# Decay tiles of a state-space scan from a full-height selector, and z projection tiles placed among the short convolution tiles

### What does this kernel compute?

```python
def _segsum(a):  # out[i, j] = sum_{k=j+1}^{i} a_k for i >= j, -inf above
...
da = (dt * a).reshape(b, nc, CHUNK, G, J).transpose(0, 3, 4, 1, 2)
acs = jnp.cumsum(da, axis=-1)
...
lm = jnp.exp(_segsum(da))
cb = jnp.einsum('bclgn,bcsgn->bgcls', cc, bc)
y_diag = jnp.einsum('bgjcls,bcsgjp->bclgjp', cb[:, :, None] * lm, xd)
...
xbc = jax.nn.silu(_dwconv(p_ssd[..., :XBC], conv_w, conv_b))   # 24 tiles of 128 columns
dt = jax.nn.softplus(p_ssd[..., XBC:] + dt_bias)
...
z = p[..., Z_OFF:POOL_OFF].reshape(b, L, G, gw)                 # 16 tiles of 128 columns
y = _rmsnorm(y.reshape(b, L, G, gw) * jax.nn.silu(z), ssd_norm_w.reshape(G, gw))
```

### What was edited?

The plan gets a helper for z tiles. z tiles 0 to 3, which stood behind the convolution tiles of group 1, now stand one behind each of the short convolution tiles 20 to 23; the remaining z tiles stand behind the convolution tiles of their own group (4 to 7 behind group 1, and so on). The eviction of the `dt` tile and the start of the `dt` job come one round later. The decay tile of a head was three matmuls for each direction: a 64-row column selector against the high part of the cumulative sums, the same against the low part, and a mask. Now the high part lies in partitions 0 to 63 and the low part in 64 to 127 of one tile, the selector `pick` is 128 rows high, and two matmuls are left. To get the sums into both halves, two VectorE copies write them twice side by side before the transpose.

```diff
--- before.py
+++ after.py
@@ -255,25 +255,28 @@
     startup(s)
     s.add("ev_conv", s.tiles["conv", 16])
     s.add("ev_conv", s.tiles["conv", 17])
+    def z(m):
+        s.lin("z", m, [("w_in_s", 24 + m)], T)
+        silu.add(m)
+
     for g, m in enumerate((18, 19, 0, None)):
         s.posts.append((5, lambda g=g: s.add("silu", 16 + g)))
         s.posts.append((14, lambda g=g: s.add("btok", g)))
         conv(20 + g)
-        s.posts.append((1, lambda g=g: s.add("silu", 20 + g)))
+        s.posts.append((3, lambda g=g: s.add("silu", 20 + g)))
         if m is not None:
             s.add("ev_conv", s.tiles["conv", m])
-        if g == 1:
+        if g == 2:
             s.add("ev_dt", s.tiles["dt", 0])
             s.jobs.append(dt())
             s.pace[0] = 3.1
+        z(g)
     group(0)
-    for g in range(4):
-        if g < 3:
-            s.finish(1)
-            group(g + 1)
+    for g in range(1, 4):
+        s.finish(1)
+        group(g)
         for m in range(4 * g, 4 * g + 4):
-            s.lin("z", m, [("w_in_s", 24 + m)], T)
-            silu.add(m)
+            z(m)
     tokens_of(0)
     tokens_of(1)
     s.finish()
@@ -650,7 +653,8 @@
     dtda = carve(512).rearrange("p (a t c) -> p a t c", a=2, t=4)
     dtk, dak = dtda[:, 0], dtda[:, 1]
     acs, wst, edec, eacs = (carve3(4, 64) for _ in range(4))
-    acsT = pair(1, T)
+    acsT = carve(T, F32R)
+    pick = carve(64, F32R)
     identR = carve(P, F32R)
     masks = [carve(P, F32R) for _ in range(2)]
     xst = ring(2, lambda: carve3(4, 512), f0)
@@ -1056,7 +1060,9 @@
             S.take(rings["aux_b"], "dt", 3)
             ps = S.buf("dt", 3)
             g.wait_ge(*S.freed("dt", 3), *at("dt_v", "acs"))
-            turn(lambda q: ps[0:64, q * P:(q + 1) * P], lambda q: acs[:, 2 + q, :], 2).then_inc(*up("dt_pe", "acsT"))
+            twice = S.buf("z", 5)
+            g.wait_ge(*at("dt_v", "twice"))
+            turn(lambda q: ps[:, q * P:(q + 1) * P], lambda q: twice[:, q * P:(q + 1) * P], 2).then_inc(*up("dt_pe", "acsT"))
 
         def ssd(gr):
             pb, pd = banks[5], banks[6:8]
@@ -1112,8 +1118,7 @@
                 g.wait_ge(*S.freed("decay", gr, h), *at("dt_v", "acsT"), *at("init_v", "identR"))
                 for d in range(2):
                     rs, o = d * 32 + 8 * gr + h, pb.t[:, d * T:(d + 1) * T]
-                    mm(o, identR[0:64, rs:rs + 1].to_broadcast([64, P]), acsT[0][0:64, 0, :], True, False)
-                    mm(o, identR[0:64, rs:rs + 1].to_broadcast([64, P]), acsT[1][0:64, 0, :], False, False)
+                    mm(o, pick[:, rs:rs + 1].to_broadcast([P, P]), acsT, True, False)
                     ins = mm(o.rearrange("p (q l) -> p q l", q=2), masks[d], identR.unsqueeze(1).to_broadcast([P, 2, P]), False, True)
                 ins.then_inc(*up("ssd_pe", "decay", gr, h))
                 if h >= 3:
@@ -1388,7 +1393,7 @@
             fn(dtk[:, 2:4, :], dtk[:, 2:4, :], ACT.Ln).then_inc(*up("dt_a", "ln"))
             yield
             g.wait_ge(*at("dt_pe", "acsT"))
-            fn(acsT[0][0:64, 0, :], S.buf("dt", 3)[0:64, 0:T], ACT.Copy).then_inc(*up("dt_a", "acsT"))
+            fn(acsT, S.buf("dt", 3)[:, 0:T], ACT.Copy).then_inc(*up("dt_a", "acsT"))
 
         def ssd(gr):
             for _ in range(4):
@@ -1756,6 +1761,7 @@
             g.wait_ge(*at(*f0))
             ts(masks[0], triB, 2.0 ** 30, -2.0 ** 30, ALU.mult, ALU.add)
             ts(masks[1], triF, 2.0 ** 30, -2.0 ** 30, ALU.mult, ALU.add)
+            tt(pick, ident[:, 0:64], ident[:, 64:P], ALU.add)
             e.tensor_copy(identR, ident).then_inc(*up("init_v", "identR"))
 
         def stage(p):
@@ -1789,6 +1795,8 @@
                 S.free("mods", layer, j, half, i, by=("mod_v", "mv" if half else "mv0", layer, j + 6 * i))
 
         def ev_dt(t):
+            S.claim(Es[2], "z", 5)
+            S.free("z", 5, by=("dt_pe", "acsT"))
             for i, b in enumerate((Es[0], Es[1], xws[0], xws[1], xws[2])):
                 S.claim(b, "z", i)
                 S.free("z", i, by=[("dt_v", "dtda"), ("dt_pe", "z")])
@@ -1843,6 +1851,10 @@
             e.tensor_copy(acs[:, :, 0:32], ps[:, 0:128].rearrange("p (t c) -> p t c", t=4)).then_inc(*up("dt_v", "acs0"))
             e.tensor_copy(acs[:, :, 32:64], ps[:, 128:256].rearrange("p (t c) -> p t c", t=4)).then_inc(*up("dt_v", "acs"))
             S.free("dt", 1, by=("dt_v", "acs"))
+            twice = S.buf("z", 5)[:, 0:T].rearrange("p (q a c) -> p q a c", q=2, a=2)
+            g.wait_ge(*at("dt_v", "acs"))
+            e.tensor_copy(twice[:, :, 0, :], acs[:, 2:4, :])
+            e.tensor_copy(twice[:, :, 1, :], acs[:, 2:4, :]).then_inc(*up("dt_v", "twice"))
             tot = S.buf("dt", 2)[:, 0:256].rearrange("p (t c) -> p t c", t=4)
             g.wait_ge(*at("dt_v", "acs"), *at("dt_a", "edec"))
             tt(wst, tot, acs, ALU.subtract).then_inc(*up("dt_v", "w"))
@@ -1855,7 +1867,7 @@
             g.wait_ge(*at("dt_a", "ln"))
             tt(dtk[:, 2:4, :], dtk[:, 2:4, :], acs[:, 2:4, :], ALU.subtract).then_inc(*up("dt_v", "lnb"))
             g.wait_ge(*at("dt_a", "acsT"))
-            tt(acsT[1][0:64, 0, :], S.buf("dt", 3)[0:64, 0:T], acsT[0][0:64, 0, :].bitcast(F32), ALU.subtract).then_inc(*up("dt_v", "acsT"))
+            tt(acsT[64:P, :], S.buf("dt", 3)[64:P, 0:T], acsT[64:P, :].bitcast(F32), ALU.subtract).then_inc(*up("dt_v", "acsT"))
             S.free("dt", 3, by=("dt_v", "acsT"))
 
         def ev_conv(t):
```

### What did one profiled run look like?

One profiled execution on the slowest core, in us unless ns is written; L12 is line 12 of the kernel. 1 busy time (PEld: TensorE's weight loads), 2 busy tenths in 40 slices (PEclk: granted clock), 3 DMA queues, 4 the chain that ended last, 5 costly groups with the idle time before them and its releaser, 6 DMA issues.

```text
span 3645.1 us, 58585 instructions
## 1 busy us (share of the span) xinstructions
PE 3500.0 (96%) x24952; PEld 3213.3 (88%) x24952; DVE 2413.8 (66%) x2992; ACT 1556.7 (43%) x2184; POOL 172.7 (5%) x328
## 2 busy tenths in 40 slices
PE   7889999999999999999999989999987999999999
PEld 3477678789999989999999977888986899999999
DVE  6776566446777776687777556777687666545544
ACT  3245444434333344433334444555445444334443
POOL 0000000000000000000000001000000000000000
PEclk9999999999999999999999999999999999999999
DMA  7622124458888767787776647555553477565555
GB/s 283 231 90 82 60 87 133 173 170 275 274 280 281 242 226 257 263 265 251 244 247 229 181 142 256 182 184 168 168 188 121 165 263 265 180 188 187 187 183 177
DMA packets 201429, 731.92 MB, mean 201 GB/s; under 512 B 22352, under 2 KB 22608, under 8 KB 200656
## 3 DMA queue, kind: packets, MB, share of 16 engines
q1 hardware_dynamic: 153792, 551.20, 45.0%
q0 software_dynamic: 46656, 171.99, 15.1%
q10 hardware_dynamic: 720, 4.98, 0.3%
HBM read 725.98 MB, written 2.10 MB: 200 GB/s over the span
## 4 chain that ended last, share of the span: by engine, by line
PE 87%; DVE 9%; ACT 2%; issue 2%; DMA 0%; ACTq 0%; DVEq 0%
PE ps L855 86%; DVE t L1697 3%; DVE wlo L1765 1%; ACT whi L1343 1%; PE ps L1020 1%; DVE hT L1697 1%; DVE t L2228 1%; DVE res L1697 0%; DMA res<-in_xT 0%; DVE t L2266 0%; DVE t L1989 0%; DVE hT L2032 0%; DVE hT L1998 0%; DVE t L1868 0%; DVE hT L1753 0%
## 5 line engine op out<-in xcount | busy, mean ns | idle before, releaser
L855 PE MATMUL ps<-hT,whi 128*128 128x256 f32 (+1 forms) x11360 | 2204.8, 294 | 0.0
L855 PEld LDWEIGHTS ps<-hT,whi 128*128 128x128 f32 x11360 | 1798.2, 189 | 60.8 <-issue 7.4
L855 PE MATMUL ps<-hT,wlo 128*128 128x256 f32 (+1 forms) x5680 | 1715.5, 302 | 49.6 <-DVE wlo L1765 16.7
L1765 DVE TENSOR_TENSOR wlo<-raw,whi 128x1024 fp32r<-128x1024 f32 (+1 forms) x990 | 1191.0, 1206 | 845.6 <-ACT whi L1343 844.1
L1343 ACT ACTIVATE whi<-raw 128x1024 fp32r<-128x1024 f32 (+1 forms) x990 | 1029.0, 1042 | 921.7 <-PE ps L855 915.9
L855 PEld LDWEIGHTS ps<-hT,wlo 128*128 128x128 f32 x5680 | 1076.6, 190 | 107.5 <-issue 68.2
L855 PE MATMUL ps<-t,whi 128*128 128x256 f32 x3136 | 563.7, 283 | 0.0
L1697 DVE SCALAR_TENSOR_TENSOR t<-t,misc 128x1024 f32<-128x1024 f32 (+1 forms) x488 | 542.3, 1138 | 18.0 <-DMA t<-in_w_mod 14.7
L855 PEld LDWEIGHTS ps<-t,whi 128*128 128x128 f32 x3136 | 485.5, 190 | 0.4
L855 PE MATMUL ps<-t,wlo 128*128 128x256 f32 x1568 | 446.8, 285 | 4.9 <-DVE wlo L1765 4.9
L855 PEld LDWEIGHTS ps<-t,wlo 128*128 128x128 f32 x1568 | 298.3, 190 | 6.0 <-DVE wlo L1765 3.6
(11 more groups left out here) (210 smaller groups left out, 1587.0 us busy)
## 6 DMA issues: line engine op xcount, KB each, us to landing
raw<-in_w_in_s SPq DMA_DIRECT2D x250, 512.0 KB, 4.6
t<-in_w_mod POOLq DMA_DIRECT2D x192, 512.0 KB, 4.8
raw<-in_w_ffn_gu SPq DMA_DIRECT2D x176, 512.0 KB, 5.0
raw<-in_w_gu SPq DMA_DIRECT2D x176, 512.0 KB, 4.5
t<-in_w_ada POOLq DMA_DIRECT2D x128, 512.0 KB, 5.2
t<-in_w_ada_s SPq DMA_DIRECT2D x64, 512.0 KB, 4.7
raw<-in_w_out SPq DMA_DIRECT2D x64, 512.0 KB, 4.5
raw<-in_w_ffn_down SPq DMA_DIRECT2D x64, 512.0 KB, 4.3
```

The costliest lines, as they stand in the source:

```text
L855: return e.matmul(o, l, r, start=start, stop=stop)
L1765: tt(lo[:, 0:n], S.buf("raw", p)[:, 0:n], hi[:, 0:n].bitcast(F32), ALU.subtract).then_inc(*up("lo", p))
```

### What were the times without the change?

| what | value |
|---|---|
| time, median of 3 runs | 3642.81 us (3640.78 to 3656.89) |
| profiled execution: time / span | 3646.9 us / 3645.1 us |
| PE, busy share of the span | 3500.0 us, 96% |
| DVE (VectorE) | 2413.8 us, 66% |
| ACT (ScalarE) | 1556.7 us, 43% |
| low part of a weight piece, DVE line 1765 | 990 times, mean 1206 ns |
| high part of a weight piece, ACT line 1343 | 990 times, mean 1042 ns |
| granted TensorE clock, mean | 0.977 of full |

### What was predicted before the run?

TensorE bounds the whole span but is not always fed between 200 and 695 us, with VectorE the limit during short convolution tiles. Gains 12 + 14 + 7 = 33 us, less a little for new waits, give 3611 us; range 3598 to 3627.

### What happened to the run time?

Change in run time: -1.0%.

The changed kernel took 3612.88 us (median of 4 runs, 3605.26 to 3616.51) against 3648.66 us of before (4 runs beside it, 3640.78 to 3656.89): a ratio of 0.9899, 95% interval 0.9867 to 0.993. That is 36 us less. The profiled spans differ by 35.1 us, 3645.1 to 3610.0.

The account below looks back on a forecast made before the run.

Parts of the forecast that it names:

- the decay part: Decay tiles, where TensorE is full: losing 64 of 128 selector matmuls at 0.11 us each saves 7 us.
- the filled short tiles: Short convolution tiles, VectorE the limit: four z tiles lengthen the stretch some 10 us, cost 22 us elsewhere; 12 us gained.
- the paced ends: Group ends: z planned before the ssd job needs it paces its last segments; 14 of some 20 us gained.
- The two added copies: Extra copies for the decay part: under 1 us, off the path.
- The burst before the end of the part: Burst of ssd segments before 695 us: forecast to stay.
- the forecast way to a slower kernel: VectorE full past short tiles, silu waits delaying splits, longer last burst: 35 us against 33, 3650 us; slower by over 0.5% 0.02.

### Why was the prediction right in its total and wrong in its terms?

The time, 3612.88 us, lies within 2 us of the forecast 3611 us and well inside 3598 to 3627 us. The forecast was a gain of some 32 us from 3642.81 us, the measured one is 36 us from 3648.66 us. The sum came out by luck: a term four times too small (7 us for the decay part, measured 30) and two terms too large (12 us for the filled short tiles, measured nothing; 14 us for the paced ends, where the whole new order gave 6.5) cancelled. The reasons were mostly wrong.

**The main cause is the height of the selector matmuls, and the full-height selector gives 30 of the 36 us.** With the selector alone, and all tiles in the old order, the kernel took 3616.86 us, 0.9911 of before. The old decay tile went from 128-row matmuls to 64-row ones and back for each of two directions: four passages per head, 128 in all. The two projection matmuls ahead of a head's step and its ten matmuls took 2.09 us with four passages (before), 1.69 us with two (the same six decay matmuls reordered: 3632.81 us, 14 us faster than before) and 1.30 us with none (three full-height matmuls for each direction: 3616.73 us, 23.9 us faster than 64-row ones in the same order of tiles, 3640.66 us). Leaving two matmuls out as well gives 1.07 us. Over 32 heads, the passages are 32 x 0.79 = 25 us and the 64 matmuls 7 us, together 32 us, where the kernel's time fell by 30.

The Trainium skill, "TensorEngine Tiling (Array Packing)", section "Key Properties", says: "Mode switching requires drain: Changing tiling mode (not just tile) drains the TensorE". The runs agree if 64 rows and 128 rows count as two such modes, and put a price on it here: 0.20 us a passage. That it is a drain isn't seen in the trace. What is seen is that the weight load of the step's first matmul starts together with it (both at 346.46 us) in before, and 0.11 us ahead of it in the changed kernel (372.56 and 372.67 us).

**The step that failed: "64 x 0.11 = 7 us" for the decay part.** The 0.11 us was the spacing of projection matmuls, all of full height, applied to matmuls that stand between two changes of height. The trace of before already held it: the masks, full-height matmuls of 256 columns, took a mean of 385 ns, where projection matmuls of the same shape had 280 to 291 ns, and a head's ten matmuls took 1.76 us from the first one's start where ten at 0.11 us are 1.1 us. What the runs show in place of 7 us is 30 us (3616.86 against 3647.14 us with the selector alone).

**"12 us gained" by filling the short convolution tiles: nothing was gained.** The prediction took VectorE's load in that stretch (over 90% busy) as a limit that leaves TensorE free for other tiles, and added only the splits of the new pieces, 10 us. The stretch from the start of the short tiles to the first weighing of group 0 grew by 21.85 us, 94.17 to 116.02, the full price of the four tiles. The chain of waits of the changed kernel shows how: a round of a short tile and a z tile takes 14.0 us (in order of time: start, us, what; PE L859 are TensorE's matmuls, DVE L1880 and L1702 VectorE's taps, DVE wlo L1771 the low part of a weight piece):

```profile
196.38 5.22 PE ps L859 x42
...
202.76 0.49 DVE t L1880
203.79 0.49 DVE t L1702
204.31 0.49 DVE t L1702
205.31 0.67 DVE t L1880
206.00 0.76 DVE t L1702
...
208.36 0.75 DVE t L1702
209.10 1.14 DVE wlo L1771
210.38 5.18 PE ps L859 x42
216.00 0.72 PE ps L859 x6
216.75 0.50 DVE t L1880
...
224.38 5.19 PE ps L859 x42
```

VectorE can't start the taps of a short tile before TensorE has finished it; then it applies them, then those of a long tile (0.67 and 4 x 0.76 us), and only behind them in its queue comes the low part of the next piece, for which TensorE waits. The two engines take turns, and VectorE idles 5.6 us between 210 and 230 us. In before, the same chain went from one short tile's taps (203.59 us) to the next one's (212.21 us) through VectorE alone, in 8.6 us: VectorE was the limit there, as predicted, and with the z tiles added it no longer was. With the short tiles filled but the z tiles of groups 0 to 2 still late, the kernel took 3620.78 us, no faster than the 3616.86 us without any filling, though that kernel also had a longer last burst.

**"14 us gained" by pacing the ends of the ssd jobs: the mechanism is real, but this order reaches only part of it.** The prediction looked only at the wait for z tiles and took the segments as paced once z was in time. It didn't count the matmul time that is left for them. In the changed kernel no z tiles follow group 0, so its ssd job has only the tiles of group 1 to run under, and its last 5 segments still come in a burst; TensorE is idle 6.3 us from 380 to 400 us at a granted clock of 0.77. With z tiles 0 to 3 behind group 0 and nothing in the short tiles, no segments are left for the bursts at the ends of the first two ssd jobs (7 are left for the last burst), TensorE's waits for the weighing product fall from 6.0 to 1.2 us, and the kernel takes 3603.33 us. From the kernel with the selector alone it differs only in the place of the z tiles, and it is 13.5 us faster (17.5 us by the ratios to before, since the two were timed in different series): about the size that the prediction gave to pacing. How much of that is pacing and how much the earlier start of the first ssd job (first weighing at 282.41 us, not 291 us) stays open. The order of the change gives 6.5 us by itself (3640.66 us, 0.998 of before).

**The rest held.** The two added copies of the cumulative sums cost nothing that can be seen: VectorE's busy time is 2413.8 us before and 2414.1 us after. The burst before the end of the part stayed, as forecast, and grew from 8 to 10 segments by the source. So the forecast way to a slower kernel can be seen in part: a longer last burst, and VectorE busy 28.1 of 30 us from 230 to 260 us. It did not outweigh the rest. (Its sum was off as well: 35 us against 33 from 3642.81 us make 3645 us, not 3650.)

### What carries over to other kernels?

Look at the height of neighbouring matmuls, and not only at their number: four 64-row matmuls of 0.11 us spacing, in two pairs among 128-row ones, cost here 0.8 us more than their spacing. The signs of it are full-height neighbours with a mean duration well above their like and idle time before the weight loads. Stack the operands to full height, or, where that can't be, put matmuls of one height side by side. Before moving work into a stretch where one engine is busy, follow the chain in order of time: if the engines take turns on each other's results, the moved work adds its full length, and it is also missing where it stood, where it may have covered something.

### What did the runs show of the hardware that I had not expected?

- Going between 64-row and 128-row matmuls cost TensorE 0.20 us each way at a full granted clock: two projection matmuls and a step of ten in 2.09, 1.69 and 1.30 us with four, two and no passages.
- Full-height neighbours share in the cost: the 64 mask matmuls showed a mean of 385 ns with four passages per head, 333 ns with two, and the 128 full-height ones of the changed kernel 282 ns. For the matmuls it is counted as busy time, and the list of TensorE's waits doesn't show it.
- It is seen in the idle time of the weight loads, which have their own row in the profile (PEld). Of their groups from 200 to 700 us, before:

```profile
L855 PEld LDWEIGHTS ps<-t 128*128 128x128 f32 x288 | 44.9, 193 | 29.7 <-issue 9.9 <-DVE t L1889 9.2 <-DVE t L1902 0.2
L855 PEld LDWEIGHTS ps<-t 64*128 64x128 f32 x128 | 18.8, 184 | 14.3 <-issue 9.6
```

These loads stood idle 44.0 us in before, 34.0 us with half as many passages and 25.0 us with the full-height selector alone. In the new order of tiles it is 41.9 us with 64-row selectors and 21.8 us with three full-height matmuls for each direction.
